# A hybrid decoder layer: pieces reordered and restaged, and the causal mask moved from GpSimd to VectorE

## What was changed

The row preamble of the mLSTM is split into eight items instead of two, the second chunk pair's loads come earlier, and state items come before the epilogue. The loads of the compression weights (cl) are spaced by three dense items instead of two and begin six items later. The sparse attention of sequence 1 is cut after the first half of kv group 1: the rest is merged into block 6, and the reload of the mixer's output (wl) waits only for the rows that it reads. The transposed mixer output is staged in the upper half of aT instead of the store buffers. The mask is an elementwise minimum with a constant of 3e38 and 0, on VectorE, in place of an affine select on GpSimd.

```diff
-    put(8, "lr1", s)
-    put(16, "lr2", s)
+    for n in range(3):
+        put(3, "lr1", s, n)
+    for n in range(5):
+        put(3.5, "lr2", s, n)
     put(4, "lr3", s)
+    put(0, "lq", s, 1)
...
-        if c % 2 == 0 and c < 14:
+        if c % 2 == 0 and 0 < c < 14:
             put(0, "lq", s, c // 2 + 1)
...
-        put(1.5, "le", s, c)
         if c < 15:
             put(1.5, "ls", s, c)
+        put(1.5, "le", s, c)
...
-    e1 = before_us(dense, marks[("in", 6)], 30.0)
+    e1 = before_us(dense, marks[("in", 6)], 38.0)
...
     for n in range(5):
-        order += [("cl", 1, n)] + plain[at:at + 2]
-        at += 2
+        order += plain[at:e0 + 6 + 3 * n] + [("cl", 1, n)]
+        at = e0 + 6 + 3 * n
...
-    order += merged(dense, marks[("in", 4)], e1, mixer_items(1)) + plain[e1:]
+    late = mixer_items(1)
+    half = 1 + [it for _, it in late].index(("no", 1, 1, 1))
+    e2 = before_us(dense, marks[("in", 7)], 35.0)
+    order += merged(dense, marks[("in", 4)], e1, late[:half]) + merged(dense, e1, e2, late[half:]) + plain[e2:]
...
-            act.copy(out=stg[t % 4][:], in_=fbanks.get(("wt", k, t))[:, :].bitcast(BF16)).then_inc(
+            act.copy(out=aT[:, 4 + t % 4, :], in_=fbanks.get(("wt", k, t))[:, :].bitcast(BF16)).then_inc(
...
# VectorE
+        def na(s, g, br, I, p, j):
+            u = (s, g, br, I, p, j)
+            if q_mask(br, I, j) is None:
+                return
+            q, which = q_mask(br, I, j)
+            piece = ptn[A_USE[("a", br, I, p, j)] % 3][:, :, q * 128:(q + 1) * 128]
+            e.wait_ge(S("c_pool"), 5)
+            e.wait_ge(S("nex"), *u, 1)
+            dve.tensor_tensor(out=piece, in0=piece, in1=keep[:, which, :].unsqueeze(1).to_broadcast([128, 2, 128]),
+                              op=ALU.min).then_inc(S("nmk").sem, S("nmk").mark(*u))
...
# GpSimd
-            e.wait_ge(S("nex"), *u, 1)
-            pool.affine_select(out=piece, in_=piece, pattern=[[0, 2], [1 - 2 * which, 128]],
-                               compare_op=ALU.is_ge if which == 0 else ALU.is_gt, fill=0.0, base=0,
-                               channel_multiplier=2 * which - 1).then_inc(S("nmk").sem, S("nmk").mark(*u))
...
-            e.wait_ge(S("nso"), s, 1, 3)
+            e.wait_ge(S("nso"), s, 1, 2 * b + 1)
```

More of the change, by code:

```diff
@@ L264, in dense_items @@
                     put(0, "hn", "sq", 0, t - 1)
-                if t >= 6 and early:
+                if t >= 5 and early:
                     uv(k, *early.pop(0)[1:])
@@ L581, in write_program @@
     negle4 = ar.alloc("negle4", [128, 512], BF16)
+    keep = ar.alloc("keep", [128, 2, 128], BF16)
     cmpmask = ar.alloc("cmpmask", [128, T], BF16)
@@ L820, in wo @@
                 for kk in range(8):
-                    ins = pe.matmul(bk[:, :], lhsT=stg[t % 4][:, kk * 128:(kk + 1) * 128],
+                    ins = pe.matmul(bk[:, :], lhsT=aT[:, 4 + t % 4, kk * 128:(kk + 1) * 128],
                                     rhs=wsb[:, kk, half * 512:(half + 1) * 512], start=(kk == 0), stop=(kk == 7))
@@ L1154, in wt_ @@
                 e.wait_ge(S("wo"), k, t - 4, 1)
[L1155 to L1158, removed]
-            act.copy(out=stg[t % 4][:], in_=fbanks.get(("wt", k, t))[:, :].bitcast(BF16)).then_inc(
+            elif k == 4 and t < 2:
+                e.wait_ge(S("cs"), 3, "mk", 3)
+            elif k == 4:
+                e.wait_ge(S("gfst"), 3)
+            act.copy(out=aT[:, 4 + t % 4, :], in_=fbanks.get(("wt", k, t))[:, :].bitcast(BF16)).then_inc(
                 S("mc").sem, S("mc").mark(k, t))
@@ L1180, in cw, with lr1 @@
                 else:
-                    e.wait_ge(S("c_pool"), 4)
+                    e.wait_ge(S("c_pool"), 5)
                     act.mul(out=Rg[g][0:127, 33:97], in_=bk[0:127, 0:64], mul=0.5).then_inc(
                         S("kc").sem, S("kc").mark(s, kvi, g))
[L1185 to L1195, removed]
+        def lr1(s, n):
+            if n == 0:
+                if s == 0:
+                    e.wait_ge(S("c_sp"), 7)
+                    e.wait_ge(S("nbf"))
+                e.wait_ge(S("ll"), s, 1)
+                act.activation(out=rowN[:], in_=rowN[:], func=AF.Exp, bias=nb_f[:, 0:1], scale=-1.0).then_inc(
+                    S("lnf").sem, S("lnf").mark(s, 0))
+            elif n == 1:
+                e.wait_ge(S("lnf"), s, 0)
+                act.activation(out=rowN[:], in_=rowN[:], func=AF.Ln, bias=1.0, scale=1.0).then_inc(
+                    S("lnf").sem, S("lnf").mark(s, 1))
+            else:
+                act.activation(out=rowI[:], in_=rowI[:], func=AF.Identity, bias=b_i[:, 0:1], scale=1.0).then_inc(
+                    S("lnf").sem, S("lnf").mark(s, 2))
         def lr3(s):
@@ L1337, in v @@
                     e.wait_ge(S("cs"), k - 1, "mk", 3)
+            if f == 4 and g == 0 and BLK[k][0] == "f2":
+                e.wait_ge(S("wo"), k, 7, 1)
             if f == GFS_F and g == 0 and k and BLK[k - 1][0] == "f1":
@@ L1442, in ch, with lr2 @@
                                          op1=ALU.add).then_inc(S("hid").sem, S("hid").mark(*key))
[L1444 to L1459, removed]
+        def lr2(s, n):
+            if n == 0:
+                e.wait_ge(S("lnf"), s, 1)
+                dve.tensor_tensor_scan(out=rowA[:], data0=rowN[:], data1=rowN[:], initial=0.0, op0=ALU.add,
+                                       op1=ALU.max).then_inc(S("row").sem, S("row").mark(s, 1))
+            elif n == 1:
+                e.wait_ge(S("row"), s, 1)
+                e.wait_ge(S("lnf"), s, 2)
+                dve.tensor_tensor(out=rowI[:], in0=rowI[:], in1=rowA[:], op=ALU.add).then_inc(
+                    S("row").sem, S("row").mark(s, 2))
+            elif n == 2:
+                e.wait_ge(S("row"), s, 2)
+                dve.tensor_tensor_scan(out=rowN[:], data0=rowI[:], data1=rowI[:], initial=0.0, op0=ALU.max,
+                                       op1=ALU.max).then_inc(S("row").sem, S("row").mark(s, 3))
+            elif n == 3:
+                e.wait_ge(S("row"), s, 3)
+                dve.tensor_scalar(out=rowN[:], in0=rowN[:], scalar1=-1.0, scalar2=None, op0=ALU.mult).then_inc(
+                    S("row").sem, S("row").mark(s, 4))
+            else:
+                e.wait_ge(S("row"), s, 4)
+                dve.tensor_tensor(out=rowA[:], in0=rowA[:], in1=rowN[:], op=ALU.add).then_inc(
+                    S("row").sem, S("row").mark(s, 5))
@@ L1739, in dve_program @@
                 tk(*it[1:])
+            elif kind == "na":
+                na(*it[1:])
             elif kind == "nb":
@@ L1849, in pool_program @@
                 w2(0, 0)
-                for n, (dst, src) in enumerate(((negle4, "c_negle4"), (cmpmask, "c_cmpmask"))):
-                    pool.dma_start(out=dst[:], in_=cd[src][:, :]).then_inc(S("c_pool").sem, S("c_pool").mark16(n))
-                pool.dma_start(out=kaug[64:96, :], in_=cd["c_ex"][:, :]).then_inc(S("c_pool").sem, S("c_pool").mark16(2))
+                for n, (dst, src) in enumerate(((negle4[:], "c_negle4"), (cmpmask[:], "c_cmpmask"),
+                                                (keep[:].rearrange("p a b -> p (a b)"), "c_keep"))):
+                    pool.dma_start(out=dst, in_=cd[src][:, :]).then_inc(S("c_pool").sem, S("c_pool").mark16(n))
+                pool.dma_start(out=kaug[64:96, :], in_=cd["c_ex"][:, :]).then_inc(S("c_pool").sem, S("c_pool").mark16(3))
                 for g in range(2):
                     pool.dma_start(out=Rg[g][:, 0:33], in_=cd["c_ov1"][:, :]).then_inc(
-                        S("c_pool").sem, S("c_pool").mark16(3 + g))
+                        S("c_pool").sem, S("c_pool").mark16(4 + g))
             elif kind == "wout1":
@@ L1865, in pool_program @@
                 le(*it[1:])
-            elif kind == "na":
-                na(*it[1:])
     def sp_program(e):
@@ L2144, in _consts @@
     c["c_negle4"] = np.tile(np.where(s <= t, 0.0, NEGV), (1, 4)).astype(np.float32)
+    c["c_keep"] = np.concatenate([np.where(s <= t, 3.0e38, 0.0), np.where(s > t, 3.0e38, 0.0)], axis=1).astype(np.float32)
     n = np.arange(128)[:, None]
```

## What the kernel has to compute

```
x = x + 1/2 * SwiGLU_1(RMSNorm(x))            # d_model 1024, d_ff 2816, seq 2048, batch 16
p = RMSNorm(x) @ w_in                         # split into the two head groups
y_mlstm = mLSTM(4 heads x 128, chunkwise, stabilised by a running max of the gates)
y_nsa   = gated sum of compressed, selected (top 16 of 32 blocks) and window (512) attention,
          8 query heads, 2 kv groups x 64, causal
x = x + concat(y_mlstm, y_nsa) @ w_out
x = x + 1/2 * SwiGLU_2(RMSNorm(x))
out = RMSNorm(x)
```

## Baseline

| | |
|---|---|
| time, median of 3 runs | 3328.44 us (3325.44 to 3516.0) |
| profiled execution | 3357.74 us, span 3356.2 us on its slowest core |
| TensorE matmul busy | 3029.8 us (90%) |
| VectorE busy | 1592.6 us (47%) |
| ScalarE busy | 1239.3 us (37%) |
| GpSimd busy | 487.2 us (15%) |

### Its profile

The page is one execution under the profiler, slowest core; times in us unless marked ns, Lnnn a source line. Parts: engine busy times, 40 slices in busy tenths (PEclk is TensorE's granted clock), DMA queues, the critical chain, the costliest instruction groups (busy, mean ns, idle before and its releaser), DMA issues.

```text
span 3356.2 us, 58827 instructions; the slowest of 8 cores (3317.5 to 3356.2 us)
## 1 busy us (share of the span) xinstructions
PE 3029.8 (90%) x19016; PEld 1517.2 (45%) x19016; DVE 1592.6 (47%) x3163; ACT 1239.3 (37%) x2599; POOL 487.2 (15%) x987
## 2 busy tenths in 40 slices
PE   6999899987989987999996787888898989999999
PEld 3444554454544454544453543344444444444444
DVE  3334634564674455344454366544444435435435
ACT  3003421234332566534462342335653544113211
POOL 1001110101111212111120121111211111001000
PEclk8888999998999999999998898999999999999999
DMA  8336684563454463423268445413532326247342
GB/s 167 63 56 150 138 132 76 140 144 79 101 106 73 96 142 88 80 53 59 51 160 158 96 88 116 88 32 67 158 61 49 58 35 177 51 76 177 81 76 76
DMA packets 217511, 324.95 MB, mean 97 GB/s; under 512 B 57516, under 2 KB 133932, under 8 KB 217200
## 3 DMA queue, kind: packets, MB, share of 16 engines
q0 software_dynamic: 76928, 179.58, 32.6%
q1 hardware_dynamic: 140288, 141.61, 14.3%
HBM read 433.07 MB, written 67.63 MB: 149 GB/s over the span
## 4 chain that ended last, share of the span: by engine, by line
PE 72%; DVE 8%; issue 6%; DMA 6%; ACT 5%; POOL 1%; DVEq 0%; SPq 0%; ACTq 0%; POOLq 0%
PE bank L745 18%; PE bank L765 16%; PE bank L754 16%; PE bank L780 5%; PE bank L975 4%; PE bank L994 3%; PE bank L794 3%; PE bank L821 2%; ACT ptn L1261 2%; PE bank L729 1%; DMA wr<-w_proj 1%; DMA mq<-stg 1%; DMA xs<-x 1%; DVE xs L1353 1%; DMA k4b<-mk 1%
## 5 line engine op out<-in xcount | busy, mean ns | idle before, releaser
L745 PE MATMUL bank<-hT,wr 128*128 128x512 bf16 x2816 | 694.0, 391 | 13.9 <-DVE aT L1342 12.0
L754 PE MATMUL bank<-hT,wr 128*128 128x512 bf16 x2816 | 690.3, 390 | 7.9 <-DVE th L1327 7.8
L765 PE MATMUL bank<-w2b,aT 128*128 128x512 bf16 x2816 | 651.6, 390 | 4.5 <-DVE xs L1353 4.3
L1261 ACT ACTIVATE ptn<-bank 128x512 bf16<-128x512 f32 (+3 forms) x1088 | 467.2, 498 | 371.7 <-PE bank L975 322.7
L1095 ACT ACTIVATE th<-bank 128x512 f32<-128x512 f32 x352 | 210.1, 597 | 1014.7 <-PE bank L745 1008.6
L1327 DVE SCALAR_TENSOR_TENSOR th<-th,bank 128x512 f32<-128x512 f32 x352 | 241.9, 687 | 652.2 <-ACT th L1095 652.1
L1353 DVE SCALAR_TENSOR_TENSOR xs<-bank,xs 128x512 f32<-128x512 f32 x384 | 262.5, 689 | 355.8 <-PE bank L765 353.7
L765 PEld LDWEIGHTS bank<-w2b,aT 128*128 128x128 bf16 x2816 | 275.7, 100 | 340.4 <-issue 73.9
L745 PEld LDWEIGHTS bank<-hT,wr 128*128 128x128 bf16 x2816 | 270.9, 100 | 337.3 <-issue 86.6
L754 PEld LDWEIGHTS bank<-hT,wr 128*128 128x128 bf16 x2816 | 271.4, 100 | 333.1 <-issue 79.6
L1342 DVE TENSOR_TENSOR aT<-th,bank 128x512 bf16<-128x512 f32 x352 | 241.6, 686 | 199.9 <-PE bank L754 197.6
(11 more groups left out here) (181 smaller groups left out, 2458.9 us busy)
## 6 DMA issues: line engine op xcount, KB each, us to landing
wr<-ffn_w POOLq DMA_DIRECT2D x176, 512.0 KB, 5.8
xs<-x SPq DMA_DIRECT2D x64, 512.0 KB, 7.2
w2b<-ffn_w POOLq DMA_DIRECT2D x16, 2048.0 KB, 17.7
wr<-w_proj POOLq DMA_DIRECT2D x52, 512.0 KB, 5.5
x<-xs SPq DMA_DIRECT2D x32, 512.0 KB, 3.5
out<-xs SPq DMA_DIRECT2D x32, 512.0 KB, 7.2
w2b<-ffn_w POOLq DMA_DIRECT2D x8, 1536.0 KB, 11.4
hT<-mix SPq DMA_DIRECT2D x16, 512.0 KB, 8.0
```

The costliest lines, as they stand in the source:

```text
L745: ins = pe.matmul(bu[:, :].rearrange("p (t i) -> p t i", t=4), lhsT=wt[:, 0, kk, :], rhs=hT[:, 4 * tg:4 * tg + 4, kk, :], start=(kk == 0), ...
L754: ins = pe.matmul(bv[:, :].rearrange("p (t i) -> p t i", t=4), lhsT=wt[:, 1, kk, :], rhs=hT[:, 4 * tg:4 * tg + 4, kk, :], start=(kk == 0), ...
L765: ins = pe.matmul(by[:, :], lhsT=aT[:, f, t * 128:(t + 1) * 128], rhs=w2b[:, f, half * 512:(half + 1) * 512], start=(f == 0), stop=(f == l ...
L1261: act.activation(out=ptn[n % 3][:, half, c0:c1], in_=mbanks.get(("nqk", u, half))[:, c0:c1], func=AF.Exp, scale=SC_N).then_inc(S("nex").se ...
```

## A guess before measuring

TensorE was taken to bound the kernel, busy 3029.8 of 3356.2 us. The terms summed to 70 us, counted as about 60 because some would reappear as other waits, giving 3268 us, range 3220 to 3325.

## Measured

Faster: a run takes 1.0% less time than it did.

The changed kernel takes 0.9899 of the time before, with a 95% interval of 0.9859 to 0.9939: 1.0% faster, about 34 us. The profiled execution took 3298.15 us, span 3296.6 us on core 0.

What follows compares the result with a forecast made beforehand.

Steps and rivals of the forecast that it cites:

- The mask is net zero: Sparse attention's mask on VectorE: the shorter piece is offset by VectorE waiting in order for exponentials, ahead of dense evictions; zero.
- The strongest way to the other side: VectorE blocks for about 0.3 us of TensorE time at each of 352 masks, 105 us, ending near 3370 us.
- Stretching the attention gives 20 us back: Sequence 1's sparse attention, 2060 to 2800 us: thinning returns 20 of 49.7 us waiting for exponentials, masks and compressed branch.
- only the idle pockets can shrink: TensorE: FFN-only stretches run at 42 of 42 us, so only the idle, about 326 us, mostly beside the mixer, can shrink.
- The wait for projection weights gives 10: TensorE's 18.8 us wait behind a burst of compression loads: the loads are only spaced out, so 10 us is taken.
- The earlier load takes the wait for the second pair's keys: TensorE's 12.8 us wait for the second chunk pair's keys should nearly vanish with the earlier load: 10 us.
- The split row preambles and the new staging give 22: Two row preambles: splitting scan, bias and norm work and freeing the staging copy give back some 22 of 33.8 us.
- The clock gives 8 back: The longest pockets show a granted clock of 0.76; fewer long gaps should return about 8 us.

## Review

### Why the prediction was right in direction and wrong in size

The prediction said faster by about 60 us, 3268 us in the range 3220 to 3325 us, as a sum of 70 us from the order and nothing from the mask. The time is 3294 us, in the range, and the gain a little over half of the forecast. All the order changes together, with the mask left on GpSimd, made the kernel 72 us faster (ratio 0.9784): that this is so near to the 70 forecast is luck, because one term, the stretching, was far too small and most of the others brought nothing that shows in the time.

The main cause of the measured outcome: merging the second half of sequence 1's attention into block 6 makes the kernel about 68 us faster (with this alone on the kernel before, the ratio was 0.9795), and the mask on VectorE takes back half of it, 36 us. With the mask returned to GpSimd and all else of the change kept, the kernel took 3258.8 us in place of 3294.5, a ratio to before of 0.9784 in place of 0.9899; the mask alone, in the old order, made the kernel 1.64% slower.

Point by point:

- "The mask is net zero" is the step that failed: a term put at nothing that measured 36 us. The prediction weighed a shorter instruction against VectorE waiting in order for the exponentials. The instruction is indeed shorter (292 ns against 406), but what counts is what stands ahead of it: a top-k or a convolution step. TensorE's longest wait for a mask, 6.2 us, lies behind a top-k of some 4.4 us, a norm of 1.28 us and two evictions, and its waits for masks sum to 51.4 us (26.4 before), 37.9 of them in nine waits behind a top-k or a convolution. Putting only the 28 masks within two score steps behind a top-k or a convolution on GpSimd gave 3267.6 us, so 27 of the 36 us come from 8% of the masks. VectorE's waiting for the exponentials, which the prediction had weighed, stayed in that run (171.9 us, 176.8 in the change). The Trainium skill, "PSUM — Partial Sum Buffer", section "Engine vs sequencer instructions", calls the queues of ScalarE, VectorE and GpSimd strict FIFO; the trace agrees, with a mask of 0.48 us (two instructions) that starts only when the 6.8 us of work ahead of it are over, 5 us after its exponentials. The strongest way to the other side had named VectorE's mask, with some 0.3 us of TensorE time at each of 352, 105 us in all. Its direction came true, 36 us in the new order and 55 us in the old, but not its mechanism: TensorE waited for 39 of the masks, and most of that time in nine.
- "Stretching the attention gives 20 us back" was right in mechanism and mis-sized. The term was worked out from three kinds of small waits, 49.7 us, in the stretch from 2060 to 2800 us. Alone it gave 68 us, and taking it out of the change cost 71 us. Two things were left out of the sum: the mLSTM items in front of block 5 are thinned too, since one ratio spreads all items of a merged stretch (from block 3's projections to block 4's first group, 412 us became 379), and TensorE's busy time fell with its idle time (1199.97 to 1175.85 us from there to the end of block 6, idle 175 to 128 us), where the prediction had said that only the idle pockets can shrink. The mean granted clock there was 0.96 in place of 0.95.
- "The wait for projection weights gives 10" was right in mechanism and rather too small: 18.8 us became 6.9 (30.5 became 9.0 on core 5), and with the loads packed again it was 22.1 us and the time 3311 to 3315 us, some 18 us more than the change, from two runs.
- "The earlier load takes the wait for the second pair's keys" was wrong: 12.8 us became 20.5. It was the wrong load. The second pair, which the change moved, had landed in 4.0 us before; the one that waits comes later (the sixth pair before, issued at 2005.07 us; the fourth after, issued at 1950.67 us), and the change left its place in the list as it was. Reading the chain instead of the total of waits would have told that. GpSimd issues a 2 MB FFN load and the output projection's weights, also 2 MB, just before it:

```profile
1943.70 1.01 POOL L1803 DMA_DIRECT2D w2b<-ffn_w  x1
1944.71 0.90 POOL L1813 DMA_DIRECT2D h2T<-w_out  x1
1948.32 0.56 POOL L1791 DMA_DIRECT2D wr<-ffn_w  x1 [2.71 <-PE bank L761]
```

  The chain of the kernel after has the keys behind them for 32 us:

```profile
1950.67 32.24 DMA k4b<-mk
```

  The Trainium skill, "DMA: Bandwidth & Descriptors", section "Issuing engines are not separate DMA queues", says that DMAs of different issuers run on the same 16 engines and interleave. The trace agrees: this load of SyncE takes 32.24 us beside GpSimd's loads, at a mean busy share of the DMA engines of 0.95 from 1943 to 1986 us, where the median of its eight is 4.5 us. That moving GpSimd's loads away would free it was not tested.
- "The split row preambles and the new staging give 22" did not show. Waits of 12.0 us for a product and 7.8 us for the staging copy became 2.1 us (the longest) and 5.0 us, but 9.3 us of waiting for the row scans came in their place (on core 5 the waits in the first preamble fell only from 19.3 to 14.1 us). In all, the change with its mask on GpSimd (0.9784) is not distinguishable from the stretching alone (0.9795, intervals overlap), though it holds the spaced loads, the split preambles and the staging besides. On core 5, from block 3's projections to block 4's first group, it took 359 us against 379 with the stretching alone; the change with the loads packed again took 387 there, so these 20 us go with the spaced loads and nothing is left for the preamble and the staging. Neither was run by itself.
- "The clock gives 8 back" is not shown: 0.76 became 0.86 and 0.88 in the two pockets, but of another core, and on core 5 the mean granted clock of the whole span was 0.968 before and after.

### What to carry to other kernels

Before an operation is moved to a less loaded or faster engine, look at what stands ahead of it in that engine's order: an instruction of 0.3 us on the path of TensorE can cost what the run in front of it takes, up to 6.2 us here, and an average load of half the engine tells nothing of that. Where a mixed stretch has many small waits, spreading it over more of the dense work can be worth more than these waits: here 68 us, where they summed to 49.7 us and 20 had been counted. When a bundle moves the time little, take each part alone: here two parts of 68 and 36 to 55 us stood against each other.

### What the runs showed of the hardware

Two elementwise operations of two bf16 operands on VectorE let a fixed part be estimated that is larger than the prediction's 0.25 us per mask allowed for: the product of 127x512 takes 420 ns and the mask's minimum of 128x256 takes 292, which by these two alone is 0.5 ns per element of a row and about 160 ns per instruction. GpSimd's affine select of the same piece takes 406 ns, and from 396 to 1475 ns in all; the shorter and steadier time on VectorE did not help.
